# Mixture of experts: the first pair's tokens from one-hot products instead of a gather

### What does this kernel compute?

```python
combine = jnp.einsum('nk,nke->ne', weights, jax.nn.one_hot(expert_id, MOE_EXPERTS, dtype=F32)).astype(h.dtype)
hid = jax.nn.silu(jnp.einsum('nd,edf->nef', xf, lp['moe_w_gate'])) * jnp.einsum('nd,edf->nef', xf, lp['moe_w_up'])
out = jnp.einsum('nef,ne,efd->nd', hid, combine, lp['moe_w_down'])
```

### What was edited?

The tokens of pair 0 are no longer gathered. TensorE multiplies hT, which is still in SBUF, by the one-hot tile of the first two experts (24 matmuls in two halves, accumulated over the three regions), and the product lies in PSUM as `turn_x` would have left it. List 0 is made behind these products and list 1 behind the gate and up products of pair 0. GpSimd begins with the gather of pair 1, which waits for the products, because it writes over a part of hT. VectorE copies xf before it makes list 0, and makes list 1 in the loop. The products of constants (`keep_warm`) are one fewer at the end of the router stage, and two ahead of the wait for the first one-hot tile where five stood behind the lists. In a second pass over an expert's list, which is taken only if a list has over 64 tokens, hT is first read back from h_rows.

```diff
@@ -2075,7 +2075,7 @@
             for r, (t0, n) in enumerate(REG):
                 mm = pe.matmul(K.ps[0:32, 3, 0:NEXP], K.ones[0:n, 0:32], sel[0:n, 2, r, :], start=(r == 0), stop=(r == 2))
             mm.then_inc(s("rt_counts"), 1)
-            keep_warm(K, pe, 0, 4)
+            keep_warm(K, pe, 0, 3)
 
         @block.vector
         def _(dve):
@@ -2239,6 +2239,8 @@
         def _(sp):
             with sp.If(turn > 0):
 
+                for r, (t0, n) in enumerate(REG):
+                    sp.dma_start(R.hT[0:n, r, :], K.d["h_rows"][t0:t0 + n]).then_inc(s("tokens_back"), 16)
                 for j in range(SLOTS):
                     load_expert(K, sp, l, slice(j, j + 1), j)
                     load_down(K, sp, l, slice(j, j + 1), j, wd)
@@ -2282,7 +2284,7 @@
             with pool.If(turn == 0):
                 pool.wait_ge(K.lsem("h_stored"), 48 if l else 64)
             pool.wait_ge(s("lists_ready"), 1)
-            gather(0)
+            pool.wait_ge(s("x_turned1"), 1)
             gather(1)
             for p in range(PAIRS):
                 if p + 2 < PAIRS:
@@ -2297,7 +2299,7 @@
                                         in_=y[:, p % 2, :], in_offset=None, bounds_check=2 * T - 1, oob_is_err=False
                                         ).then_inc(K.lsem(f"y_stored{p % 2}"), 16)
             for b in range(2):
-                pool.wait_ge(K.lsem(f"x_loaded{b}"), ALL)
+                pool.wait_ge(K.lsem(f"x_loaded{b}"), ALL - 16 * (1 - b))
                 pool.wait_ge(K.lsem(f"y_stored{b}"), ALL - 16 * b)
             pool.wait_ge(s("rows_loaded2"), 16)
             for name in ("x_loaded0", "x_loaded1", "y_stored0", "y_stored1"):
@@ -2308,9 +2310,8 @@
             def turn_x(p, half):
 
                 if half == 0:
-                    pe.wait_ge(K.lsem(f"x_loaded{p % 2}"), 16 * (p // 2 + 1))
-                if p:
-                    pe.wait_ge(s(f"xf_ready{half}"), p)
+                    pe.wait_ge(K.lsem(f"x_loaded{p % 2}"), 16 * ((p + 1) // 2))
+                pe.wait_ge(s(f"xf_ready{half}"), p)
                 for k in range(4):
                     c0 = (4 * half + k) * P
                     mm = pe.transpose(K.ps[:, X + half, k * P:(k + 1) * P], xg[:, p % 2, c0:c0 + P], K.ident[:, :])
@@ -2328,11 +2329,22 @@
                                        start=(r == 0), stop=(r == 2))
                 mm.then_inc(s("listed"), 1)
 
+            def pick_x(half):
+
+                for k in range(4):
+                    c0 = (4 * half + k) * P
+                    for r, (_, n) in enumerate(REG):
+                        mm = pe.matmul(K.ps[:, X + half, k * P:(k + 1) * P], R.hT[0:n, r, c0:c0 + P],
+                                       pick[0:n, 0, r, 0:2].rearrange("p e c -> p (e c)"), start=(r == 0), stop=(r == 2))
+                mm.then_inc(s(f"x_turned{half}"), 1)
+
+            keep_warm(K, pe, DN + 1, 2)
+            with pe.If(turn > 0):
+                pe.wait_ge(s("tokens_back"), 48)
+            pe.wait_ge(s("pick_ready"), 1)
+            for half in range(2):
+                pick_x(half)
             list_slots(0)
-            list_slots(1)
-            keep_warm(K, pe, DN + 1, 5)
-            for half in range(2):
-                turn_x(0, half)
             for p in range(PAIRS):
                 for half in range(2):
                     pe.wait_ge(s(f"xf_ready{half}"), p + 1)
@@ -2348,6 +2360,8 @@
                     if k == 3:
                         mm.then_inc(s("gu_low"), 1)
                 mm.then_inc(s("gu_done"), 1)
+                if p == 0:
+                    list_slots(1)
                 if p + 1 < PAIRS:
                     turn_x(p + 1, 0)
                 pe.wait_ge(s("hid_ready"), p + 1)
@@ -2481,10 +2495,11 @@
 
             choose(0)
             choose(1)
+            copy_x(0)
             lists(0)
-            lists(1)
-            copy_x(0)
             for p in range(PAIRS):
+                if p == 0:
+                    lists(1)
                 if p + 2 < QUADS:
                     choose(p + 2)
                 dve.wait_ge(s("gate_ready"), p + 1)
```

### What does the profiler show before the change?

The page is one execution under the profiler, slowest core; times in us unless marked ns, Lnnn a source line. Parts: engine busy times, 40 slices in busy tenths (PEclk is TensorE's granted clock), DMA queues, the critical chain, the costliest instruction groups (busy, mean ns, idle before and its releaser), DMA issues. The chain is left out here.

```text
span 1854.0 us, 22632 instructions
## 1 busy us (share of the span) xinstructions
PE 1743.2 (94%) x8530; PEld 1057.4 (57%) x8530; DVE 736.0 (40%) x1559; ACT 384.1 (21%) x659; POOL 86.7 (5%) x103
## 2 busy tenths in 40 slices
PE   6999999989889989999999999999989999999997
PEld 2666666756557744433466666676665576543334
DVE  2163165757333342221245242566563243332214
ACT  1023031234330031111111232122441301211112
POOL 0000000011000001111000000000110000111110
PEclk9999999999999999999989999999999999899998
DMA  8656543252676858999855553324447674599994
GB/s 328 210 196 229 180 125 107 95 175 89 200 258 243 369 215 320 424 422 423 340 191 197 204 202 137 111 65 141 152 138 235 217 293 184 199 418 424 422 420 155
DMA packets 116078, 438.14 MB, mean 236 GB/s; under 512 B 19450, under 2 KB 60698, under 8 KB 88706
## 3 DMA queue, kind: packets, MB, share of 16 engines
q1 hardware_dynamic: 94786, 413.28, 59.5%
q10 hardware_dynamic: 12256, 13.19, 2.2%
q0 software_dynamic: 8928, 10.22, 1.6%
HBM read 428.53 MB, written 30.41 MB: 248 GB/s over the span
## 5 line engine op out<-in xcount | busy, mean ns | idle before, releaser
L395 PE MATMUL ps<-s_proj_and_h,w_in_tiles 128*128 128x320 f32 x1280 | 350.6, 434 | 1.5 <-DVE s_proj_and_h L241 1.5
L395 PEld LDWEIGHTS ps<-s_proj_and_h,w_in_tiles 128*128 128x128 f32 x1280 | 241.5, 190 | 115.9 <-issue 14.7
L187 PE MATMUL ps<-s_proj_and_h,w_in_tiles 128*128 128x320 f32 x960 | 285.2, 446 | 9.1 <-PEq L1460 6.7
L187 PEld LDWEIGHTS ps<-s_proj_and_h,w_in_tiles 128*128 128x128 f32 x960 | 181.5, 194 | 88.5 <-issue 23.4
L2346 PE MATMUL ps<-s_proj_and_h,t_ex_xf 128*64 128x512 f32 x1024 | 228.8, 600 | 2.3 <-ACT t_ex_xf L2527 1.7
L2346 PEld LDWEIGHTS ps<-s_proj_and_h,t_ex_xf 128*64 128x64 f32 x1024 | 73.9, 138 | 147.1 <-issue 145.0
L1949 PE MATMUL ps<-s_proj_and_h,w_merge 128*128 128x320 f32 x512 | 138.5, 433 | 0.0
L1949 PEld LDWEIGHTS ps<-s_proj_and_h,w_merge 128*128 128x128 f32 x512 | 97.9, 191 | 41.0 <-issue 1.0
L2371 PE MATMUL ps<-w_down_slots,t_ex_hf 128*64 128x512 f32 x512 | 116.9, 599 | 2.5 <-DVE t_ex_hf L2493 1.0
L2491 DVE TENSOR_TENSOR t_ex_hid<-t_ex_hid,ps 128x256 f32<-128x256 f32 x32 | 13.5, 422 | 234.1 <-ACT t_ex_hid L2539 234.1
L211 PE MATMUL ps<-s_k_causal,s_k_ones 128*128 128x320 f32 x190 | 71.5, 525 | 6.8 <-PEq L1828 4.1
(11 more groups left out here) (489 smaller groups left out, 1979.1 us busy)
## 6 DMA issues: line engine op xcount, KB each, us to landing
s_proj_and_h<-w_gate_up SPq DMA_DIRECT2D x56, 2048.0 KB, 21.2
w_in_tiles<-w_in SPq DMA_DIRECT2D x140, 512.0 KB, 3.7
w_down_slots<-w_down SPq DMA_DIRECT2D x60, 1024.0 KB, 19.8
w_mod_panels<-w_mod SPq DMA_DIRECT2D x32, 1024.0 KB, 7.9
page_keys<-pages_k SPq DMA_DIRECT2D x128, 144.0 KB, 3.5
s_proj_and_h<-w_gate_up SPq DMA_DIRECT2D x16, 1024.0 KB, 19.3
w_merge<-w_branch SPq DMA_DIRECT2D x14, 1024.0 KB, 5.1
s_proj_and_h<-w_mod SPq DMA_DIRECT2D x8, 1024.0 KB, 15.9
```

Source lines behind the costliest of these rows:

```text
L187: mm = pe.matmul(K.ps[:, self.BANKS[i % 2], 0:T], self.win[:, j, k, :], K.h[:, k, :], start=(k == 0), stop=(k == KD - 1))
L395: mm = pe.matmul(K.ps[:, n % BANKS, 0:T], win[:, j, k, :], K.h[:, k, :], start=(k == 0), stop=(k == KD - 1))
```

### What were the times without the change?

| | us |
|---|---|
| median of 3 runs | 1857.32 |
| lowest, highest | 1854.82, 1865.30 |
| profiled execution | 1856.0 |
| its span in the trace | 1854.0 |
| TensorE busy | 1743.2 (94%) |
| VectorE busy | 736.0 (40%) |
| ScalarE busy | 384.1 (21%) |
| gate and up products, both layers | 228.8 |
| down products, both layers | 116.9 |

### Faster or slower?

New time over old: 1.0033, so close to no change.

Over 20 runs of each kernel the median went from 1858.31 us to 1865.20 us. The ratio is 1.0033, with a 95% interval of 1.0020 to 1.0046: the change made the kernel slower by 0.33%, about 6.1 us (0.0033 x 1858). The profiled execution took 1864.11 us, its span is 1862.3.

What follows compares the result with a forecast made beforehand. At the experts' start the kernel was taken to wait on a chain of latencies, then on weights. Gains of 4.2 and 2.7 us, less list 1 and gather 1, net 4 us a layer, 8 in two: 1849 us, range 1840 to 1859.

Steps and rivals of the forecast that it cites:

- Half of the chances: Whole kernel: chance 0.50 of a time within 0.5% of before; 0.41 faster, 0.09 slower by over 0.5%.
- the sum behind 1849: Start of the experts stage: a net gain of 4 us a layer, two layers, 8 us.
- The first gate product was to start 4.2 us earlier: Layer 0, experts' start: without pair 0's gather, its landing and list 1, first gate product at about 694.1, not 698.36.
- the 7.2 read from transposes of the same size: TensorE, before the first gate products: 48 picking instructions at 0.15 us each, about 7.2 us.
- the gate products were to give 2.7 us more: Pair 0's gate products: with TensorE kept busy and the clock holding, 9.88 us become about 7.2.
- List 1 behind the gate products was priced at 1.8 us: Behind pair 0's gate products: list 1 now stands there and costs 1.8 us.
- the forecast gave back 2.9 and kept 4: Each layer: list 1's 1.8 us and TensorE's wait for gather 1 eat part, leaving net 4 us.
- Gather 1: Start of weights: issued after list 0, near 697; landings run 2.7 to 14.5 us; TensorE must wait before finishing pair 0.
- the feared way to about 1865 us: Gather 1 takes 14.5 us, lands near 712; pair 0's down products end some 4 us later in each layer.
- What the first gate products gain, the stream of weights was to gain: Experts' start: DMA share is 0.38, next weights asked for when half the first gate products are done; their gain can carry over.

### Why was the prediction wrong?

The forecast was 1849 us in a range of 1840 to 1859; measured were 1865.2 us against 1858.3 before, 0.33% slower (ratio 1.0033, interval 1.0020 to 1.0046). Half of the chances lay on a time within 0.5% of before, where it fell; but the sum behind 1849 was a gain, and a loss came.

The main cause of the measured outcome: the change put list 1 behind the first gate products, and on VectorE ahead of pair 0's hidden product (the activated gate times the up products, which the down products wait for). List 1 is that of pairs 2 and 3; pair 0 does not need it. The hidden product came 3.58 us behind the start of its gate's activation, where it had come 0.41 behind it; TensorE stood idle for 2.18 us, its granted clock fell from 1.00 to 0.57 over the 8 us from 709, and the down products took 5.61 us in layer 0 and 6.26 in layer 1, not 3.65. With list 1 moved behind the hidden product on VectorE, and nothing else, the kernel took 1855.2 us (ratio 0.9974 to the kernel before, interval 0.9947 to 1.0001); with only the move of list 1 made in the kernel before, it took 1872.0 us (1.0053, interval 1.0028 to 1.0077).

Step by step:

- The first gate product was to start 4.2 us earlier. Right in kind, too large: 3.2 us in layer 0 (14.30 to 11.07 us behind the first one-hot tile) and 2.3 in layer 1 (13.34 to 11.05). The 48 picking instructions took 8.42 us, not the 7.2 read from transposes of the same size: 0.175 us each, not 0.15. In layer 1 the gather of the kernel before had not been the limit, which a sum made of layer 0 alone, and doubled, could not see: its rows landed 3.2 us behind the issue (5.1 in layer 0), at 1599.0 us, and TensorE, at a granted 0.52 from 1596 to 1602, first turned them at 1601.59, behind products of constants. With list 1's move alone the first gate product came as early there (10.93).
- If the clock held, the gate products were to give 2.7 us more. It held through picking and gate products (granted 1.00), and in layer 0 these went from 9.88 to 7.09 us. In layer 1 they had taken 7.09 before, so this came once, not twice.
- List 1 behind the gate products was priced at 1.8 us. This is the step that failed. It counted TensorE's time for the list (measured 1.50) and left out VectorE, which turns the list into row numbers and works in the order of its program. There the list and the next one-hot tile stood ahead of the hidden product that TensorE needs. From activation to first down result pair 0 took 6.63 us before and 13.08 after. Of these 6.45 us, 3.28 are the clock (with four products of constants in the wait it took 9.80), 2.40 the wait (with list 1 behind the hidden product 7.40), and 0.77 is left; it fits list 1's products on TensorE (1.50 us) but was not isolated. Of the 6.9 us that the start was to gain a layer, the forecast gave back 2.9 and kept 4; measured were 6.01 gained and 6.45 lost in layer 0, 2.27 and 6.48 in layer 1. The Trainium skill, "PSUM — Partial Sum Buffer", section "Engine vs sequencer instructions", states that the queues of ScalarE, VectorE and GpSimd are strictly first in, first out; the trace agrees: the hidden product's input was ready at 704.94 us and the product began at 708.14, 0.04 us behind the end of the one-hot tile.
- Gather 1 (the gather of pair 1) was to fall into the weight stream, take up to 14.5 us and hold TensorE: the feared way to about 1865 us. The time came out, by luck; the reason did not. The gather was issued at 699.70 us, ahead of the first weights (701.12), and landed 4.1 us later. TensorE turned pair 1's first half right behind list 1's products, from 705.80, 6.1 us behind the gather's issue, and the wait of 2.18 us was ended by VectorE.
- What the first gate products gain, the stream of weights was to gain. Only if the down products follow. The first weights were asked for 6.0 us earlier in layer 0 (14.77 us behind the first one-hot tile, at 701.12, not 20.78), but the next ones wait for the down products: the DMA engines fell to 0.59 of their time between 709 and 717 us, and at pair 14 TensorE waited 0.9 us for weights.

The balance of a layer is thus -6.01 + 6.45 = +0.44 us in layer 0 and -2.27 + 6.48 = +4.21 in layer 1, by the first down result; both kernels keep the same pace from pair 1 to pair 12, so nothing makes up for it; waits for weights near the ends of the layers add 0.9 and 0.7.

### What carries over to other kernels?

When work is moved behind another piece on one engine, follow its product through every engine that handles it, and look at what stands behind it in each engine's program order: a list that costs 1.5 us on TensorE held up VectorE's next product, and with it TensorE, for over 5. A wait of TensorE is paid twice if its clock falls behind it: here 2.40 us of waiting brought 3.28 us of slower products, so such a wait is to be removed, or at least filled. A gain summed in one layer and doubled has to be read in the other layer too.

### What did the runs show that was not expected?

The granted clock fell without any idle time. With both lists' products, 24 instructions in 2.84 us, put between the picking products and the gate products (1859.5 us, ratio 0.9996), TensorE was busy for 3.00 of 3.00 us, and its clock was 0.66 over the next 5 us, in both layers; with one list there, 12 instructions in 1.50 us, as in the changed kernel, it stayed at 1.00. A busy engine in the trace is not yet one that keeps its clock.

In layer 0 the first gather of the kernel before was not held by its list. The list stood at 687.89 us and the gather was issued at 691.16, 3.27 us later; in layer 1 the list stood at 1595.01 and the gather was issued at 1595.83, 0.82 later. In layer 0 the DMA engines were busy with weights at that time, in layer 1 they were nearly idle (share 1.03 from 684 to 689 us, 0.15 from 1590 to 1596). This fits the gather's other wait, for the token rows to be stored, but no run isolated that.
